# Five reorderings in a one-core trunk kernel: opening, end of the sample attention, prompt attention, start of the trunk

**Profile.** The page is one execution under the profiler, slowest core; times in us unless marked ns, Lnnn a source line. Parts: engine busy times, 40 slices in busy tenths (PEclk is TensorE's granted clock), DMA queues, the critical chain, the costliest instruction groups (busy, mean ns, idle before and its releaser), DMA issues. The chain is left out here.

```text
span 2874.1 us, 46574 instructions
## 1 busy us (share of the span) xinstructions
PE 2768.7 (96%) x17064; PEld 2549.4 (89%) x17064; DVE 1335.0 (46%) x3071; ACT 819.8 (29%) x1536; POOL 401.2 (14%) x553
## 2 busy tenths in 40 slices
PE   8999999999999899979799999999999999999999
PEld 6988999999998777756588887799999999999999
DVE  7555422543544686444465565665443321233321
ACT  4221101111111444444355564322321110111100
POOL 1121000222221343367400000000000000000000
PEclk9999999999999899999898899999999999999999
DMA  4222223132243788777612132233211123111132
GB/s 163 78 75 69 72 91 128 62 114 98 77 144 95 219 240 245 174 211 217 163 42 74 71 99 70 111 137 142 91 44 44 44 76 120 60 44 44 47 103 92
DMA packets 195735, 308.19 MB, mean 107 GB/s; under 512 B 42657, under 2 KB 148192, under 8 KB 193464
## 3 DMA queue, kind: packets, MB, share of 16 engines
q1 hardware_dynamic: 158100, 225.19, 25.2%
q0 software_dynamic: 19696, 60.97, 6.2%
q10 hardware_dynamic: 17780, 20.01, 2.3%
HBM read 240.27 MB, written 79.84 MB: 111 GB/s over the span
## 5 line engine op out<-in xcount | busy, mean ns | idle before, releaser
L2910 PE MATMUL tr_ps<-tr_act_in_r,tr_w_hi 128*128 128x364 f32 (+1 forms) x2496 | 485.2, 330 | 0.0
L2910 PEld LDWEIGHTS tr_ps<-tr_act_in_r,tr_w_hi 128*128 128x128 f32 x2496 | 426.8, 189 | 0.0
L2910 PE MATMUL tr_ps<-tr_wide_r,tr_w_hi 128*128 128x364 f32 (+1 forms) x1632 | 317.5, 330 | 0.0
L2910 PEld LDWEIGHTS tr_ps<-tr_wide_r,tr_w_hi 128*128 128x128 f32 x1632 | 279.1, 189 | 0.0
L2910 PE MATMUL tr_ps<-tr_act_in_r,tr_w_r 128*128 128x364 f32 (+1 forms) x1248 | 276.8, 330 | 0.0
L2910 PEld LDWEIGHTS tr_ps<-tr_act_in_r,tr_w_r 128*128 128x128 f32 x1248 | 218.2, 189 | 0.5 <-issue 0.5
L64 PE MATMUL hg_ps<-tokens_hi,gw_lo 128*128 128x364 f32 (+1 forms) x576 | 197.2, 342 | 7.8 <-POOLq L94 3.6
L65 PE MATMUL hg_ps<-tokens_r,gw_hi 128*128 128x364 f32 (+1 forms) x576 | 192.3, 334 | 0.0
L66 PE MATMUL hg_ps<-tokens_hi,gw_hi 128*128 128x364 f32 (+1 forms) x576 | 192.3, 334 | 0.0
L2910 PE MATMUL tr_ps<-tr_wide_r,tr_w_r 128*128 128x364 f32 (+1 forms) x816 | 181.1, 330 | 5.5 <-DVE tr_act_in L3152 5.5
L3111 DVE TENSOR_TENSOR tr_w_r<-tr_w,tr_w_hi 128x1024 fp32r<-128x1024 f32 (+2 forms) x76 | 103.6, 1364 | 150.6 <-ACT tr_w_hi L3010 150.2
(11 more groups left out here) (530 smaller groups left out, 5283.8 us busy)
## 6 DMA issues: line engine op xcount, KB each, us to landing
cc_pages<-cache_in SPq DMA_DIRECT2D x256, 128.0 KB, 3.4
tr_w<-w_gate_up_in SPq DMA_DIRECT2D x44, 512.0 KB, 3.4
sa_v_pages<-cache_in POOLq DMA_DIRECT2D x256, 64.0 KB, 2.7
proj_feat<-hg_g_stage POOLq DMA_DIRECT2D x24, 544.0 KB, 4.2
tr_act_in<-proj_feat SPq DMA_DIRECT2D x24, 544.0 KB, 5.3
sa_k_pages<-cache_in SPq DMA_DIRECT2D x200, 64.0 KB, 3.0
gw<-w_gates_in SPq DMA_DIRECT2D x24, 512.0 KB, 3.6
tr_w<-w_down_in SPq DMA_DIRECT2D x16, 704.0 KB, 4.0
```

The lines of the kernel that those rows point to most:

```text
L2910: last = pe.matmul(ps[:, 3 * bs + c, 0:z - a], wp, xp[:, a:z], start=(k == 0 and n == 0), stop=(k == len(tiles) - 1 and n == 2))
```

**Old kernel.**

| what | value |
|---|---|
| median of 3 runs | 2879.79 us (2872.53 to 2886.21) |
| profiled execution, its own time | 2875.59 us |
| its span | 2874.1 us |
| PE busy | 2768.7 us, 96% of the span |
| PEld / DVE / ACT / POOL busy | 89% / 46% / 29% / 14% |
| granted TensorE clock, mean | 0.97 |

**Computes.**

```python
xn = rms_norm(x, w["norm_mix"])                                   # opening
(hq, hf, hi, hg, su, nq, ...) = jnp.split(xn @ w["w_in"], IN_OFFSETS, axis=-1)
o_b, s5_re, s5_im = s5_layer(su, ...)                             # step, mag, cos, sin from a_re, a_im, log_dt
...
o_cmp, p_cmp = attend_dense(q, k_cmp, v_cmp, dist_c, dist_c >= 0, rel_bias)   # sample and prompt attention
idx = select_blocks(p_cmp.sum(axis=2), qpos, n_sel)
o_sel = sel_attend(q, qpos, idx, kb, vb, rel_bias)
o_win = win_attend_prompt(q, k_win, v_win, rel_bias)
o_c = g[:, :, 0] * o_cmp + g[:, :, 1] * o_sel + g[:, :, 2] * o_win
...
m = sigmoid(ga) * (o_a @ wb[0]) + sigmoid(gb) * (o_b @ wb[1]) + sigmoid(gc) * (o_c @ wb[2])   # trunk
x = x + m @ w["w_out"]
gate, up = jnp.split(rms_norm(x, w["norm_ffn"]) @ w["w_gate_up"], [D_FF], axis=-1)
x = x + (silu(gate) * up) @ w["w_down"]
```

**Change tried.** Five orders of work change; nothing is computed otherwise. In the opening the small parameter loads go from the queue of SP to that of ACT, the second weight tile is split earlier and by VectorE instead of GpSimd, and the row of norms is worked out behind the column. At the end of the sample attention VectorE writes the last selected output ahead of splitting the selected keys, and SP waits for fewer value pages before it loads the prompt's keys. In the prompt attention the score matmuls are parted: selected scores of unit n, turning of unit n-1, near (window and compressed) scores of unit n, values of unit n-1. In the trunk the first gates are scaled and go through the sigmoid inside the loop of the gated unit ahead, not behind it.

```diff
@@ opening, sync @@
-            for dst, src in ((par[:, ARE], a_re), (par[:, AIM], a_im), (par[:, LDT], log_dt)):
-                sp.dma_start(dst, src).then_inc(S["par_in"], 16)
-            sp.dma_start(gain[:], g_mix).then_inc(gain_in, 16)
             for k in range(KD):
                 sp.dma_start(x[:, k], x_t[:, k]).then_inc(x_in[k], 16)
@@ opening, gpsimd @@
-            weights_lo(1)
             for q in range(NQ):
                 regroup(q)
                 weights_lo(q + 2)
@@ opening, tensor @@
                 if n % NTL == 0:
-                    pe.wait_ge(wt_split, n // NTL)
+                    if n == NTL:
+                        pe.wait_ge(second_split, 2)
+                    else:
+                        pe.wait_ge(wt_split, n // NTL - 1)
@@ opening, scalar @@
+            act.dma_start(gain[:], g_mix).then_inc(gain_in, 16)
+            for dst, src in ((par[:, ARE], a_re), (par[:, AIM], a_im), (par[:, LDT], log_dt)):
+                act.dma_start(dst, src).then_inc(S["par_in"], 16)
             act.wait_ge(S["par_in"], 48)
...
-            act.wait_ge(var_eps, 2)
-            act.activation(row[:], row[:], ACT.Sqrt).then_inc(root, 1)
...
+            weights_hi(1)
+            act.wait_ge(var_eps, 1)
+            act.activation(rcol[:], rcol[:], ACT.Sqrt).then_inc(root, 1)
...
                 if n == 4:
-                    weights_hi(1)
+                    act.wait_ge(var_eps, 2)
+                    act.activation(row[:], row[:], ACT.Sqrt).then_inc(root, 1)
@@ opening, vector @@
+            def second_weights_lo(h):
+                dve.wait_ge(wt_hi_set, 1)
+                tt(wt_lo[:, 1, 4 * h:4 * h + 4], wt[:, 1, 4 * h:4 * h + 4], wt_hi[:, 1, 4 * h:4 * h + 4], SUB).then_inc(second_split, 1)
...
             tokens_lo(KD - 1)
+            second_weights_lo(0)
             dve.wait_ge(ident_set, 16)
...
             ts(rcol[:], rcol[:], 1.0 / D, EPS, MUL, ADD).then_inc(var_eps, 1)
+            dve.wait_ge(root, 1)
+            dve.reciprocal(rcol[:], rcol[:]).then_inc(rcol_set, 1)
             for bank, (a, b) in zip(SSQ, COLS):
                 last = ts(row[:, a:b], ps[:, bank, 0:b - a], 1.0 / D, EPS, MUL, ADD)
             last.then_inc(var_eps, 1)
-            dve.wait_ge(root, 1)
-            dve.reciprocal(rcol[:], rcol[:]).then_inc(rcol_set, 1)
+            second_weights_lo(1)
@@ sample attention, sync @@
-            for n in range(NCK):
+            for n in range(NCK - 3):
                 sp.wait_ge(v_in[1][n], 8 * 16 * (NP2 // 2))
             sp.wait_ge(blk_mm, NP2)
             pa.load_keys(sp, heads_t, pa.kw_t, 5 * P, pa.win_in)
@@ sample attention, vector @@
             split_keys(pa.win_in, 32, pa.kw_t, pa.kw_hi, pa.kw_lo)
+            selected_out(NP2 - 1)
             split_keys(pa.sel_in, 32, pa.ks_t, pa.ks_hi, pa.ks_lo)
...
             split_keys(pa.cmp_in, 16 * 2 * NG, pa.kc_t, pa.kc_hi, pa.kc_lo)
-            selected_out(NP2 - 1)
@@ prompt attention, tensor @@
-            def scores(n):
+            def selected_scores(n):
                 if n >= 1:
                     pe.wait_ge(S["sel_neg"], n)
-                    pe.wait_ge(S["win_neg"], n)
...
+            def near_scores(n):
+                if n >= 1:
+                    pe.wait_ge(S["win_neg"], n)
...
-            def values(n):
-                pe.wait_ge(S["exp_done"], 3 * (n + 1))
+            def turn_probs(n):
+                pe.wait_ge(S["exp_done"], 3 * n + 1)
                 for c in range(0, len(tiles), 4):
...
+                    if any(kind != "s" for kind, k in tiles[c:c + 4]):
+                        pe.wait_ge(S["exp_done"], 3 * (n + 1))
...
                 for n in range(h * NT, (h + 1) * NT):
-                    scores(n)
+                    selected_scores(n)
+                    if n >= 1:
+                        turn_probs(n - 1)
+                    near_scores(n)
                     if n == 1:
                         pe.wait_ge(first.values_in, 16 * 3)
                     if n >= 1:
                         values(n - 1)
+            turn_probs(NH * NT - 1)
             values(NH * NT - 1)
@@ trunk, scalar @@
                 if n == 2:
                     weights_hi(0, 0, 1, 12)
+                    act.wait_ge(scaled_set, 1)
+                    act.activation(side(0), side(0), ACT.Sigmoid).then_inc(sig, 1)
...
-            for s in range(2):
-                act.wait_ge(scaled_set, s + 1)
-                act.activation(side(s), side(s), ACT.Sigmoid).then_inc(sig, 1)
+            act.wait_ge(scaled_set, 2)
+            act.activation(side(1), side(1), ACT.Sigmoid).then_inc(sig, 1)
@@ trunk, vector @@
                 if n == 1:
+                    dve.wait_ge(rstd_set, 16)
+                    dve.wait_ge(g_in[0], 48)
+                    scale_gates(0)
                     branch_lo(0)
...
-            dve.wait_ge(rstd_set, 16)
-            dve.wait_ge(g_in[0], 48)
-            scale_gates(0)
             with dve.Fori(0, pairs - 1) as i:
```

More of the change, by code:

```diff
@@ L164, in project_stage @@
         first_in, first_hi, first_split, ident_set = [sem("first_in0"), sem("first_in1")], sem("first_hi"), sem("first_split"), sem("ident_set")
+        second_split = sem("second_split")
         wf_in = [sem("wf_in0"), sem("wf_in1")]
@@ L503, in _ @@
                     first_weights_hi(1)
-            act.wait_ge(var_eps, 1)
-            act.activation(rcol[:], rcol[:], ACT.Sqrt).then_inc(root, 1)
-            act.wait_ge(var_eps, 2)
-            act.activation(row[:], row[:], ACT.Sqrt).then_inc(root, 1)
             def weights_hi(c):
@@ L2135, in scores @@
                 last.then_inc(S["sel_mm"], 1)
+            def near_scores(n):
+                h, i = at(n)
+                g, q = h // NR, q_s[:, h % 2, i * P:(i + 1) * P]
+                if n >= 1:
+                    pe.wait_ge(S["win_neg"], n)
+                hi = (i + 1) * P
                 w0 = win_first(i) * P
@@ L2146, in scores, with tiles_of @@
                 pe.matmul(ps[:, 3, P:P + NB + 1], q, kc_hi[:, g], start=False, stop=True).then_inc(S["win_mm"], 1)
-            def values(n):
-                h, i = at(n)
-                g = h // NR
-                pe.wait_ge(S["exp_done"], 3 * (n + 1))
-                tiles = [("s", k) for k in range(i + 1)] + [("w", k) for k in range(i - win_first(i) + 1)] + [("c", 0)]
+            def tiles_of(i):
+                return [("s", k) for k in range(i + 1)] + [("w", k) for k in range(i - win_first(i) + 1)] + [("c", 0)]
+            def turn_probs(n):
+                i = at(n)[1]
+                tiles = tiles_of(i)
+                pe.wait_ge(S["exp_done"], 3 * n + 1)
                 for c in range(0, len(tiles), 4):
@@ L2166, in values @@
                     last.then_inc(S["pt_tr"], 1)
+            def values(n):
+                h, i = at(n)
+                g, tiles = h // NR, tiles_of(i)
                 if n >= 1:
@@ L3120, in attention_lo, with scale_gates @@
                                   br_hi[:, 8:12, t * P:(t + 1) * P], ALU.subtract).then_inc(tr_split, 1)
+            def scale_gates(s):
+                for b in range(3):
+                    last = dve.tensor_tensor(side(s)[:, b], side(s)[:, b], rstd[:], ALU.mult)
+                last.then_inc(scaled_set, 1)
             def branch_lo(b):
@@ L3159, in merge @@
                 dve.tensor_tensor(flat(merged[:, bass.ds(i * 2 + s, 1)]), side(s)[:, 0], side(s)[:, 2], ALU.add).then_inc(merged_set, 1)
[L3161 to L3164, removed]
             def merge_chunk(i, s, n_next):
```

**After the run.** The edit saved 1.6% of the run time.

The changed kernel takes 2834.68 us (median of 4 runs, 2831.29 to 2838.54) beside 2883.0 us before (4 runs): ratio 0.9836, 95% interval 0.9815 to 0.9858. That is 48.3 us faster; 18 us, and a time in 2849 to 2874 us, had been forecast. Beside 26 other runs of the kernel before, whose median is 2878.85 us, it is 44.2 us.

The account below looks back on a forecast made before the run. TensorE, busy 2768.7 of 2874.1 us, was taken as the bound, so only waits could be won: opening 4, sample attention 4, trunk 5, prompt attention 7, less 2 for collisions, 18 us off 2879.8: 2862 us, range 2849 to 2874.

Parts of the forecast that it names:

- no change of the granted clock is counted: Whole kernel: the forecast of 18 us won included nothing for a change of TensorE's granted clock.
- the first premise: Whole kernel: TensorE is busy for 2768.7 of 2874.1 us, so only its waits can be won.
- The five waits aimed at: TensorE's waits that the change targets, in four stages: given as 42.7 us in total.
- 7 us net of 14.3: Prompt attention: near scores fill 28 copy waits of 14.3 us; later exponentials may take some back, 7 us net.
- The opening: Start of kernel: earlier token loads win 1.3 us of 8.3, the wait for the column of norms 2.6; together 4 us.
- The sample attention: Its end: order alone wins little of the 10.6 us output wait; output's tail 3 us, earlier keys 1, counted 4.
- the output's own tail: End of sample attention: the last output's own tail leaves the chain before the next stage, about 3 us.
- the earlier split of the keys: End of sample attention: keys that are loaded earlier add about 1 us.
- The trunk: Trunk: scaling and sigmoid leave the chain ahead of the first freed banks; nearly all 5.5 us go, 5 counted.
- The other side: Prompt attention: near exponentials become the chain in most of 64 units, 38 us lost, giving 2905 us; slower given 0.05.

**Why the prediction was wrong.**

**What happened.** The forecast was 18 us faster; measured were 48.3 us (ratio 0.9836). The main cause of the difference is TensorE's clock in the prompt attention. That stage's new order alone made the kernel 23.6 us faster, without it the other reorderings made 13.8 us, both against 2878.85 us before. Of the stage's 27.9 us between the two profiles about 21 are clock (granted 0.92 before, 0.98 after, over 347 and 319 us) and 6 are waits.

**The step that failed** is the sentence that no change of the granted clock is counted, and with it the first premise, that of a TensorE busy for 2768.7 us only the waits can be won: its busy time fell by 26.4 us with the same matmuls. The profile before showed what could be won there: a granted clock of 0.92 over this stage, with the same matmul at 0.79 us in one unit and 0.50 in the next. The five waits aimed at add up to 42.5 us, not the 42.7 that the prediction gives. They were priced by their own length, in the prompt attention as 7 us net of 14.3, and that part was right (all waits of the stage but its start fell from 15.2 to 8.9 us). But behind the first pause of three of the eight heads, 0.7 us long, the clock also fell to half for 10 to 17 us: 18.7 us lost behind the stage's start.

**That the pauses are the cause** was shown from both sides. Filling those of 24 short units with 72 transposes that nobody reads, in the old order, left pauses for the copies of at most 0.4 us instead of 0.7, held the clock at 1.0 and made the kernel 15.5 us faster. Putting a pause back into the new order cost 61.8 us; in its profile the pauses put back are 9.3 us, and 51.8 us went to the clock (0.85 over 345 us). The Trainium skill, in "TensorE: Matmul & The Clock Gate", section "A second HAM failure mode: psum-queue depth-cycling", describes another kernel, in which frequent very short idles between groups of matmuls made the clock swing between half and full. The trace agrees in that the clock swung between the two levels behind pauses of at most 0.7 us; but it fell behind the first pause of a head already, and in four heads the same pauses left it at 1.0.

**The opening**, counted as 4 us won, won nothing: TensorE's idle time up to HGRN2 was 18.3 us before and 19.8 after, and 18.6 and 19.0 in two more profiles with the old opening, 18.4 and 18.9 in two with the new one. The tokens were to start 1.8 us earlier once four small loads left their queue. They did, but the small loads, now issued beside them, landed 8.0 us after issue instead of 2.0, and ScalarE takes them first: the first matmul moved from 8.3 to 11.8 us. With the loads put back it was at 8.30 us, and the idle time 15.0 us. So what is left of the opening's change won 3.3 us in that one profile; 2.6 had been counted for it, at the wait for the column of norms, which fell to 0.8 us. The Trainium skill, in "Trainium Kernel Development and Optimization", section "Key Constraints", says that transfers of all issuing queues share the same engines and interleave, so that another queue saves only issue time; the trace agrees, with the 1.8 us of the tokens and the 8.0 us of the small loads.

**The sample attention**, counted as 4 us, gave 5: from the last value matmuls to the next stage it took 8.9 us instead of 13.9. About 3.5 us of that are the output's own tail, counted as 3, and the rest the earlier split of the keys, counted as 1. That the order alone wins little of the 10.6 us wait for the last output held, because the splits of the next stage's keys still end it (a wait of 6.8 us at the next start instead of 2.5).

**The trunk**, counted as 5 us, gave 7.4 in the profiles, 5.5 of them the wait that is gone. TensorE's busy time there fell by 1.7 us with the same matmuls, which is clock again: around that wait, between 1820 and 1860 us, the granted clock was 0.91 before, and it is 1.00 in the same place after.

**The other side**, near exponentials as the chain of most units, did not come: their wait is 5.3 us in 8 units, one for each head.

**Still open**: why the same pauses let the clock fall in some heads and not in others. By what is known it is partly chance: one profile of the new order, with the loads of the opening put back, lost 291 x 0.04 = 11.6 us there with the same waits. Of the 41.5 us between the two profiles 4.3 lie in HGRN2, which was not changed, and come from a clock of 0.96 instead of 0.95 there. And the two parts run alone add up to 37 us, beside 44.2 us for both against the same 26 runs; the intervals allow it.

**What to carry to other kernels.**

In a stage of many short matmuls whose granted clock is below 1, the clock should be priced beside the waits: at most length times one minus the granted clock can be won there (here 27.8 us, of which 21 were). Independent work put into short, regular pauses, here the next scores between turning and values, can win several times the pauses' own length (here 23.6 us for 6 us of waits). A small load that an engine needs first should be issued ahead of the large ones and not beside them from another queue; here that was 3.5 us of the first matmul.

**What the runs showed of the hardware.**

- Behind a pause of 0.7 us between groups of matmuls the granted clock fell from 1.0 to 0.5, about 1 us later and for 10 to 17 us, in three of eight heads of the kernel before; in four others the same pauses left it at 1.0. With 9.3 us of pauses put into the changed kernel the clock cost 51.8 us in the profile of the slowest of eight runs, and 72 transposes that nobody reads made the kernel before faster (2863.33 beside 2878.85 us).
- The time of one kernel goes with its mean granted clock from run to run: of 26 runs of the kernel before, the lowest clock (0.964) took 2890.73 us, the two highest (0.975) 2868.57 and 2871.99 us.
- Four loads of 4 to 8 KB, issued at the same time as 544 KB tiles from another queue, took up to 8.0 us to land; ahead of them on one queue, 2.0 us or less.
